# Feed-forward of a decoder layer: bias rows made in eight steps, and a down product moved between gate and up product

## The edit

In the groups 1 to 4 the gate and up products become two calls, and in a unit with two down tiles the first down product is issued between them; VectorE adds that tile ahead of the unit's multiply. The second tile stays behind the up product. The nine bias operations leave the start of the third group; they are cut into eight steps, one behind each of the first eight units of the fourth group.

```diff
-            def gate_up(G, b, c):
+            def gate_product(G, b, c):
...
                 r.then_inc(s["pe_g"], 1)
+
+            def up_product(G, b, c):
+                m = CH[G, b, c]
+                t0, n = BTOK[b]
                 if m >= 2:
                     e.wait_ge(s["act"], m if G == NG - 1 else m - 1)
...
                 r.then_inc(s["pe_u"], 1)
+
+            def gate_up(G, b, c):
+                gate_product(G, b, c)
+                up_product(G, b, c)
...
             for G in range(1, NG - 1):
                 for b in range(NB):
                     for c in range(n_chunks(G)):
-                        gate_up(G, b, c)
                         Gd, ts = prev_tiles(G, b, c)
-                        for t in ts:
+                        gate_product(G, b, c)
+                        if len(ts) == 2:
+                            down(Gd, ts[0])
+                        up_product(G, b, c)
+                        for t in ts[-1:]:
                             down(Gd, t)
...
-            def bias_rows():
+            def bias_row_step(i):
 
                 b, hi = xsl[0], xsl[1][:, 0:512].bitcast(BF16)
...
+                if i == 0:
+                    e.memset(onb[:], 1.0).then_inc(s["bp0"], 1)
+                    e.memset(bpr[:], 0.0).then_inc(s["bp0"], 1)
+                if i == 1:
+                    e.wait_ge(s["d_bpg"], 16)
+                    e.tensor_copy(out=hi, in_=b[:]).then_inc(s["bp0"], 1)
+                if i == 2:
+                    e.wait_ge(s["bp0"], 3)
+                    e.tensor_copy(out=bpr[0:1, :], in_=hi[0:1, :]).then_inc(s["bp0"], 1)
+                if i == 3:
+                    e.tensor_tensor(out=b[:], in0=b[:], in1=hi, op=ALU.subtract).then_inc(s["bp0"], 1)
...
+                if i == 7:
+                    e.wait_ge(s["bp0"], 8)
+                    e.tensor_copy(out=bpr[64:65, :], in_=b[64:65, :]).then_inc(s["bp"], 1)
...
             for G in range(1, NG - 1):
-                if G == 2:
-                    bias_rows()
                 for b in range(NB):
                     for c in range(n_chunks(G)):
+                        Gd, ts = prev_tiles(G, b, c)
+                        if len(ts) == 2:
+                            add_down(Gd, ts[0])
                         gate_mul(G, b, c)
-                        Gd, ts = prev_tiles(G, b, c)
-                        for t in ts:
+                        for t in ts[-1:]:
                             add_down(Gd, t)
+                        if G == 3:
+                            bias_row_step(4 * b + c)
```

More of the change, by code:

```diff
@@ L1713, in dve @@
         def dve(e):
-            def bias_rows():
+            def bias_row_step(i):
                 b, hi = xsl[0], xsl[1][:, 0:512].bitcast(BF16)
[L1717 to L1730, removed]
+                if i == 0:
[9 more added lines that the diff above has]
+                    e.tensor_tensor(out=b[:], in0=b[:], in1=hi, op=ALU.subtract).then_inc(s["bp0"], 1)
+                if i == 4:
+                    e.wait_ge(s["bp0"], 5)
+                    e.tensor_copy(out=hi, in_=b[:]).then_inc(s["bp0"], 1)
+                if i == 5:
+                    e.wait_ge(s["bp0"], 6)
+                    e.tensor_copy(out=bpr[32:33, :], in_=hi[32:33, :]).then_inc(s["bp0"], 1)
+                if i == 6:
+                    e.tensor_tensor(out=b[:], in0=b[:], in1=hi, op=ALU.subtract).then_inc(s["bp0"], 1)
+                if i == 7:
+                    e.wait_ge(s["bp0"], 8)
+                    e.tensor_copy(out=bpr[64:65, :], in_=b[64:65, :]).then_inc(s["bp"], 1)
             def gate_mul(G, b, c):
```

## What the kernel has to compute

```python
h = layer_norm(DN_ALPHA * x + mix, ln1_g, ln1_b)                    # 17 tiles of 128 tokens, 1024 wide
ffn = (jax.nn.silu(h @ w_ffn_gate) * (h @ w_ffn_up)) @ w_ffn_down   # 2816 hidden columns
h = layer_norm(DN_ALPHA * h + ffn, ln2_g, ln2_b)
gate = jax.nn.sigmoid(h @ w_ple_gate + b_ple_gate)                  # b_ple_gate: the bias rows
y = h + gate * (p @ w_ple_proj)
```

## The kernel as it stood

| What | Value |
|---|---|
| time, median of 3 (lowest to highest) | 1165.42 us (1165.2 to 1168.02) |
| profiled execution: span of its slowest core | 1164.1 us |
| spans of the eight cores | 1155.2 to 1164.1 us |
| TensorE busy | 995.9 us (86%) |
| VectorE busy | 698.1 us (60%) |
| bias rows on VectorE | from 718.4 to 727.8 us, operations of 0.17 to 1.36 us |
| third group on TensorE | from 717.8 to 779.5 us |

### Its profile

One profiled execution on the slowest core, in us unless ns is written; L12 is line 12 of the kernel. 1 busy time (PEld: TensorE's weight loads), 2 busy tenths in 40 slices (PEclk: granted clock), 3 DMA queues, 4 the chain that ended last, 5 costly groups with the idle time before them and its releaser, 6 DMA issues.

```text
span 1164.1 us, 17414 instructions; the slowest of 8 cores (1155.2 to 1164.1 us)
## 1 busy us (share of the span) xinstructions
PE 995.9 (86%) x5121; PEld 487.8 (42%) x5220; DVE 698.1 (60%) x1235; ACT 347.6 (30%) x587; POOL 315.8 (27%) x267
## 2 busy tenths in 40 slices
PE   3968677777988986789999998899999998999857
PEld 1534333333534443334445444344454453444433
DVE  0278758778577777688964346453443444676665
ACT  1545444525456463331211111011111111322322
POOL 5425342302443222023244002212012000333334
PEclk9989889989999999899999999899999999999989
DMA  9715252519453452367666201515014000233333
GB/s 295 246 23 154 87 212 73 177 28 209 115 139 88 125 157 83 73 152 166 173 151 209 81 1 51 167 43 176 1 25 143 1 10 9 53 85 95 96 95 96
DMA packets 94588, 126.95 MB, mean 109 GB/s; under 512 B 57632, under 2 KB 63136, under 8 KB 94496
## 3 DMA queue, kind: packets, MB, share of 16 engines
q1 hardware_dynamic: 40608, 112.45, 30.9%
q10 hardware_dynamic: 53888, 13.38, 7.3%
HBM read 94.61 MB, written 17.83 MB: 97 GB/s over the span
## 4 chain that ended last, share of the span: by engine, by line
PE 54%; DVE 18%; issue 8%; ACT 6%; DMA 6%; POOL 4%; ACTq 2%; DVEq 1%; SPq 0%; POOLq 0%
PE psb L1526 12%; PE psb L1517 11%; PE psb L1540 11%; PE psb L552 8%; PE psb L1494 5%; DVE R L1751 2%; DVE st L1686 2%; DMA stage<-w_out 2%; DVE R L1702 2%; POOL rs L1804 2%; ACTq L1618 2%; PE psb L610 2%; ACT hb L1609 2%; DVE Z L982 1%; DMA stage<-wl 1%
## 5 line engine op out<-in xcount | busy, mean ns | idle before, releaser
L1540 PE MATMUL psb<-wds,actb 128*128 128x512 bf16 x729 | 180.2, 384 | 20.8 <-DVE R L1751 11.3
L1740 DVE TENSOR_TENSOR actb<-sgt,psb 128x512 bf16<-128x512 f32 (+2 forms) x110 | 66.7, 606 | 214.0 <-PE psb L1526 175.4
L1517 PE MATMUL psb<-hT,wgs 128*128 128x512 bf16 (+2 forms) x864 | 181.0, 350 | 6.2 <-ACT sgt L1633 5.2
L1526 PE MATMUL psb<-hT,wus 128*128 128x512 bf16 (+2 forms) x870 | 180.0, 349 | 3.2 <-DVE R L1675 2.6
L1633 ACT ACTIVATE sgt<-psb 128x512 f32<-128x512 f32 (+2 forms) x110 | 58.7, 533 | 369.6 <-PE psb L1517 340.0
L1751 DVE TENSOR_TENSOR R<-psb,R 128x512 f32<-128x512 f32 x204 | 136.9, 687 | 38.6 <-PE psb L1540 31.2
L1517 PEld LDWEIGHTS psb<-hT,wgs 128*128 128x128 bf16 x880 | 86.4, 99 | 90.0 <-issue 10.8
L1804 POOL TENSOR_TENSOR rs<-t2a,cm 128x1 f32<-128x1 f32 x34 | 44.2, 1300 | 285.7 <-DVE t2a L1691 285.7
L1526 PEld LDWEIGHTS psb<-hT,wus 128*128 128x128 bf16 x880 | 86.5, 98 | 80.0 <-issue 5.6
L552 PE MATMUL psb<-R,wA 128*128 128x512 bf16 x371 | 95.9, 407 | 25.8 <-POOL wA L231 19.6
L1540 PEld LDWEIGHTS psb<-wds,actb 128*128 128x128 bf16 x748 | 72.7, 99 | 107.6 <-issue 30.8
(11 more groups left out here) (177 smaller groups left out, 1317.5 us busy)
## 6 DMA issues: line engine op xcount, KB each, us to landing
stage<-wl SPq DMA_DIRECT2D x22, 512.0 KB, 5.2
stage<-wd SPq DMA_DIRECT2D x22, 512.0 KB, 5.3
stage<-wg SPq DMA_DIRECT2D x20, 512.0 KB, 5.1
stage<-wu SPq DMA_DIRECT2D x20, 512.0 KB, 5.4
xsl<-xp SPq DMA_DIRECT2D x16, 512.0 KB, 5.4
yp<-R SPq DMA_DIRECT2D x16, 512.0 KB, 2.9
stage<-xT SPq DMA_DIRECT2D x12, 512.0 KB, 6.6
R<-wl SPq DMA_DIRECT2D x10, 512.0 KB, 8.4
```

What stands on the lines that cost most here:

```text
L1517: r = e.matmul(ps[B_G][:, 0:n], lhsT=wgs[G % 2][:, k, hs(c)], rhs=hT[:, k, t0:t0 + n], start=(k == 0), stop=(k == 7))
L1526: r = e.matmul(ps[bank][:, 0:n], lhsT=wus[G % 2][:, k, hs(c)], rhs=hT[:, k, t0:t0 + n], start=(k == 0), stop=(k == 7))
L1540: r = e.matmul(ps[B_D[q]][:], lhsT=actb[(G * NB + b) % 2][:, c, hs(t - BTILES[b][0])], rhs=wds[G % 2][:, c, half(q)], start=(c == 0), stop ...
L1740: e.tensor_tensor(out=actb[(G * NB + b) % 2][:, c, 0:n], in0=sgt[m % 2][:, 0:n], in1=ps[u_bank(G, m)][:, 0:n], op=ALU.mult).then_inc(s["ac ...
```

## A guess before measuring

TensorE was taken to bound the feed-forward groups. From 1165.4 us, 9.2 for the bias rows and 6.8 for the order came off, giving 1149.4; a microsecond's allowance made 1150.4 us, between 1147.2 and 1155.0.

## Timing with the edit

Change in run time: -1.1%.

The kernel with the change took 1153.11 us (median of four runs; 1151.87 to 1153.38 for the three that the comparison uses) against 1165.66 us before (median of four): 12.6 us less. The ratio is 0.9887, with a 95% interval of 0.9871 to 0.9902. In the profiled executions the slowest core's span fell by 13.8 us, from 1164.1 to 1150.3 us.

A forecast was written before the change was run, and what follows sets the result against it.

The forecast's parts named there:

- The bias rows at the head of the third group cost 9.2 us.: Third group's start: TensorE's wait for VectorE's bias rows and half-clock matmuls behind it lose 9.2 us; all should go.
- The other seven units with two tiles lose 6.8 us.: Third group: second down products wait for VectorE's additions; four units lose 1.0 us each, three narrower 0.9; all should go.
- A microsecond may stay in the narrow units.: Third group's narrow units: an allowance of a microsecond for a remaining wait, taking 1149.4 to 1150.4 us.
- The steps fit into the fourth group.: Fourth group: units have 4.3 to 5.2 us TensorE work, 2.0 VectorE; steps of at most 1.36 us delay nothing.
- The strongest way to the other side: Early down products wait 1.28 us in eight units; bias steps delay fourth-group multiplies 9 us: 1168.6 us; slower 0.02.
- The time follows the group one for one.: Whole kernel: TensorE's work is unchanged, so both losses come off the time in full, 1165.4 to 1149.4 us.

## Review

### Why the prediction was right, and where it missed

The kernel became 12.6 us faster, from 1165.66 to 1153.11 us; 1150.4 us, with a range of 1147.2 to 1155.0, had been forecast. The main cause is that TensorE, the bound of the feed-forward part, no longer waits for VectorE in the third group. The waits of 10.7 us in eight pieces are gone, and with them the half clock behind the longest: the third group takes 45.9 us on every core instead of 61.5 us, 15.6 us less. The forecast had said 16.0 us, as 9.2 us for the bias rows and 6.8 us for the order of the products.

The table has what each kernel measured: the third and the fourth group on TensorE, each from its first gate product to the next group's (mean of eight cores, and the range where it is over 0.1 us), and the mean span of a core in all executions, over the cores with a mean granted clock of 0.955 or more (in brackets how many spans).

| Kernel | Third group | Fourth group | Core span |
|---|---|---|---|
| before | 61.5 us (60.6 to 61.8) | 86.5 us | 1159.9 us (56) |
| bias rows in steps in the fourth group, old order | 52.9 us | 86.5 us | 1152.2 us (42) |
| new order, bias rows at the head of the third group | 53.1 us (52.6 to 54.1) | 86.5 us | 1151.8 us (22) |
| new order, bias rows in one piece in the fourth group | 45.9 us | 88.5 us | 1146.3 us (28) |
| whole change, seven of the nine bias operations left out | 45.9 us | 86.5 us | 1144.8 us (22) |
| whole change | 45.9 us | 86.5 us | 1145.4 us (28), other chip |

The traces of the kernel before and of the whole change come from the chip of the last row; the other traces, and the core spans of the first five rows, from a second one.

- **The bias rows at the head of the third group cost 9.2 us.** On the core that the forecast read, the stretch from the group's first gate product to the second up product took 17.80 us, and the slowest core after needs 8.63 us: 9.2 us. Over the eight cores the loss is 8.0 to 9.3 us, 8.9 in the mean, since the clock came back sooner on some, and on one the wait was 5.6 and not 6.2 us. Moving the bias rows alone took 8.6 us off the third group: in the old order this unit keeps a loss of 0.3 us, which only the new order removes.
- **The other seven units with two tiles lose 6.8 us.** They lose 6.7 us: with the bias rows moved and the old order kept, the third group is 7.0 us longer than with the whole change, less the 0.3 us of the first unit. The new order alone brought more, 8.4 us. It takes 1.7 us off the loss of the first unit too: the first tile's addition, now ahead of the multiply, shortens the long wait from 6.2 to 5.6 us, and full clock is back about one product earlier. A unit of 6.18 us now takes 5.18.
- **A microsecond may stay in the narrow units.** None did: no wait of TensorE is left from 700 to 960 us on any core. This step was wrong, and without it the forecast would have been 1149.4 us.
- **The steps fit into the fourth group.** They do. The fourth group took 86.5 us before, with the steps, and with seven of the nine operations left out. Two figures behind this step were wrong and did not matter. One subtraction took 2.04 us on the slowest core, and not 1.36 us at most. And the third and the fourth unit have no down tile and only 3.46 us of TensorE's work, not 4.3 us, but VectorE's additions are missing there too. The whole bias work in one piece behind the first unit of the group cost 2.0 us, through one wait of TensorE for the multiply of two units before; at the head of the third group, with the same new order, it cost 7.2 us. So what is gained is mostly the place and partly the cut.
- **The strongest way to the other side was that the early down product waits for the additions of the tile before, and that the steps hold back the multiplies.** Neither happened: the trace after the change shows no wait of TensorE in either group.
- **The time follows the group one for one.** This was the step that missed most: of 15.6 us the slowest core's time shows 12.6. The cores themselves follow. Against 1159.9 us before, the mean span of a core fell by 7.7, 8.1, 13.6 and 15.1 us in the four experiments, in the order of the table, where the two groups together had become 8.6, 8.4, 13.6 and 15.6 us shorter (each difference is good to about 1 us). For the whole change it is 1145.4 us, against 1160.1 us in the one profiled execution of the kernel before on that chip. But the time is the span of the slowest of eight cores, and single spans scatter: from 1154.3 to 1167.9 us before, from 1135.6 to 1151.8 us after. The profiled executions show where this arises. The slowest core's span fell by 13.8 us, and not by the 17.2 us by which its time from the first to the last gate product fell, because its first gate product began 3.0 us later (507.7 us instead of 504.7) and the tail was 0.4 us longer. The token mixer ahead of it is not touched, and over the six profiled kernels the feed-forward part of single cores began anywhere from 495.3 to 516.4 us. So the shortfall is within the scatter of that part; what makes it scatter stays open.

Why the long wait cost 9 us and not 6: behind it TensorE ran at its lower clock. On core 0 before the change, the 20 us from 715 us on had a granted clock of 0.83 on average, and its timeline shows eight matmuls in 3.37 us from start to start (0.42 us each, the 1.2 GHz level), then eight in 2.96, and then eight in 1.72 (0.216 us each, the 2.4 GHz level):

```profile
722.25 3.57 PE L1540 MATMUL psb<-wds,actb 128*128 128x512 bf16 x8 [6.20 <-DVE R L1751]
725.62 3.12 PE L1517 MATMUL psb<-hT,wgs 128*128 128x512 bf16 x8
728.58 1.89 PE L1526 MATMUL psb<-hT,wus 128*128 128x512 bf16 x8
730.30 1.89 PE L1517 MATMUL psb<-hT,wgs 128*128 128x512 bf16 x8
```

The Trainium skill, in "TensorE: Matmul & The Clock Gate", section "Wait — 56ns, not 53.3ns?", gives 426.7 ns from start to start for matmuls of 512 columns at 1.2 GHz and 215.7 ns at 2.4 GHz. The trace agrees: on that core single matmuls start 0.427 us and then 0.216 us apart.

### What to carry to other kernels

Auxiliary work on an engine that is far from busy is free only where its consumer has slack. The same nine operations in one piece cost 8.6 us at the head of the group where two results per unit wait for VectorE (7.2 us in the new order), 2.0 us where TensorE can go on for two units, and nothing when cut and spread there. Where TensorE makes two products in a row into banks that another engine must empty, put independent matmuls between them. Here an up product of 0.87 us was enough in the narrowest unit, though the two additions take 1.29 us, as the second product needs only the first bank at once. Where a long wait is followed by a lower clock, price the matmuls behind it too. Judge such a change by the stretch it acts in, on every core, since an untouched part may scatter by as much as the change brings.

### What the runs showed of the hardware

- The same operation on VectorE took longer when a cast of GpSimd was already running as it began. Over the five profiled kernels that split the bias there are 280 of these operations without the two memsets. Without this a cast of 128x1024 takes 0.63 to 0.69 us, a copy of one row 0.41 to 0.42, a row's cast 0.68 to 0.69 and a subtraction 1.21 to 1.23 us. 117 operations were longer, up to 2.08 us, and all of them began while GpSimd ran a cast. None was longer of the 109 that began while GpSimd was idle, though in 41 of them GpSimd began a cast meanwhile. Of those that began under a running cast 54 were not longer, the profile's spans of GpSimd are rough, and no run varied GpSimd's work, so this is a pattern of the traces and not an experiment. It fits the slowest core after the change, where one subtraction took 2.04 us and GpSimd's cast had begun 0.08 us before it:

```profile
782.40 1.04 POOL L231 CAST wds<-stage 128x1024 bf16<-128x1024 f32 x1 [0.66 <-DMA stage<-wd]
782.48 2.04 DVE L1738 TENSOR_TENSOR xsl<-xsl 128x1024 f32<-128x1024 f32 x1
```

- The pattern also shows in the length of the long wait before the change. On the slowest core the cast of the last row began 0.23 us after a cast of GpSimd and took 1.36 us; on core 3 it began 0.08 us before one and took 0.68 us, and there it was GpSimd's cast that was longer, 1.51 us. TensorE's long wait was 6.2 us on the first and 5.6 us on the second. With the new order and the bias rows still at the head of the group it was 5.6 to 5.8 us on six cores and 4.9 us on the two where this cast took 0.68 us. The slowest core, and core 3:

```profile
726.25 1.04 POOL L231 CAST wus<-stage 128x1024 bf16<-128x1024 f32 x1 [1.41 <-DMA stage<-wu]
726.48 1.36 DVE L1730 CAST bpr<-xsl 1x1024 bf16<-1x1024 f32 x1
```

```profile
727.80 0.68 DVE L1730 CAST bpr<-xsl 1x1024 bf16<-1x1024 f32 x1
727.88 1.51 POOL L231 CAST wus<-stage 128x1024 bf16<-128x1024 f32 x1 [1.71 <-DMA stage<-wu]
```

- The nine operations add up to 9.1 us in the one piece in the fourth group (9.5 us from start to end) and to 7.4 us as steps on the slowest core after. The difference is in operations that began under a cast of GpSimd: in the piece the second cast of 128x1024 takes 1.35 us, each copy of one row 1.06 to 1.07 us and the row's cast 1.46 us; as steps they take 0.91, 0.41 to 0.42 and 0.69 us.
- Waits of 4.9 to 6.2 us were followed by the lower clock, one of 2.0 us was not. The return to full clock came sooner on some cores than on others: before the change the gate product behind the long wait took 2.96 us from start to start on core 0 and 2.29 us on core 6 (from 728.66 to 730.95 us).
